# A hybrid decoder layer on eight cores: the decay of each sample's state moved from GpSimd to VectorE

**Profiler page.** One profiled execution on the slowest core, in us unless ns is written; L12 is line 12 of the kernel. 1 busy time (PEld: TensorE's weight loads), 2 busy tenths in 40 slices (PEclk: granted clock), 3 DMA queues, 4 the chain that ended last, 5 costly groups with the idle time before them and its releaser, 6 DMA issues.

```text
span 2049.5 us, 33955 instructions; the slowest of 8 cores (2025.0 to 2049.5 us)
## 1 busy us (share of the span) xinstructions
PE 1771.0 (86%) x12710; PEld 1007.2 (49%) x12868; DVE 770.8 (38%) x1467; ACT 596.8 (29%) x891; POOL 365.4 (18%) x554
## 2 busy tenths in 40 slices
PE   2578888788787699886699998999999989999997
PEld 1235454333333344442344595447844764584464
DVE  1466765437666422417611132112311321141127
ACT  3788552235556301734720000000000000000004
POOL 0000111036566300022102011110201022021100
PEclk9799999898888699997899999999999999999998
DMA  8461346112212586469334236431733264155434
GB/s 217 96 141 53 48 70 108 18 42 73 71 53 73 113 175 132 115 97 140 50 65 69 40 66 96 83 67 27 110 67 63 42 104 79 25 74 103 72 83 175
DMA packets 72413, 173.94 MB, mean 85 GB/s; under 512 B 10528, under 2 KB 19488, under 8 KB 68640
## 3 DMA queue, kind: packets, MB, share of 16 engines
q0 software_dynamic: 55616, 111.24, 34.1%
q1 hardware_dynamic: 15632, 59.87, 9.1%
q10 hardware_dynamic: 1008, 0.67, 0.1%
HBM read 263.58 MB, written 21.42 MB: 139 GB/s over the span
## 4 chain that ended last, share of the span: by engine, by line
PE 66%; ACT 9%; DMA 8%; issue 8%; DVE 7%; POOL 1%; ACTq 0%; DVEq 0%; POOLq 0%; SPq 0%
PE ps L472 55%; DMA wu<-w_up 3%; PE ps L629 2%; PE ps L617 2%; ACT xn L1059 2%; PE ps L644 2%; DMA gn<-gnorm 2%; DMA vc_b<-cv 2%; DVE cacc L1530 1%; PE ps L690 1%; PE ps L689 1%; DVE rden L1884 1%; DMA wblk<-cmk 1%; ACT cacc L1090 1%; ACT L1062 1%
## 5 line engine op out<-in xcount | busy, mean ns | idle before, releaser
L472 PE MATMUL ps<-mixT,wg 128*128 128x512 bf16 (+1 forms) x2074 | 349.3, 320 | 20.8 <-DMA wu<-w_up 17.5
L472 PE MATMUL ps<-mixT,wu 128*128 128x512 bf16 (+1 forms) x2068 | 342.7, 316 | 2.3
L1423 ACT ACTIVATE sg<-ps 128x512 f32<-128x512 f32 x132 | 62.4, 473 | 879.9 <-PE ps L472 876.3
L1460 DVE TENSOR_TENSOR aT<-sg,ps 128x512 bf16<-128x512 f32 x132 | 70.2, 532 | 590.0 <-PE ps L472 589.5
L472 PE MATMUL ps<-wd,aT 128*128 128x256 bf16 x2432 | 271.0, 273 | 4.8 <-DVE aT L1460 3.7
L472 PEld LDWEIGHTS ps<-mixT,wg 128*128 128x128 bf16 x2112 | 162.9, 99 | 190.2 <-issue 28.7
L472 PEld LDWEIGHTS ps<-wd,aT 128*128 128x128 bf16 x2432 | 235.6, 98 | 32.5 <-issue 5.7
L472 PEld LDWEIGHTS ps<-mixT,wu 128*128 128x128 bf16 x2112 | 161.3, 98 | 166.1
L1460 DVE TENSOR_TENSOR resid<-resid,ps 128x256 f32<-128x256 f32 (+1 forms) x344 | 156.8, 463 | 175.1 <-PE ps L472 172.5
L472 PE MATMUL ps<-wblk,mixT 128*128 128x512 bf16 (+1 forms) x563 | 127.5, 384 | 2.2 <-ACT mixT L1261 1.5
L1530 DVE SCALAR_TENSOR_TENSOR cacc<-cbuf,cw,cacc 128x512 f32<-128x512 f32 x132 | 99.1, 751 | 73.0 <-ACT cacc L1090 63.2
(11 more groups left out here) (300 smaller groups left out, 2063.2 us busy)
## 6 DMA issues: line engine op xcount, KB each, us to landing
wg<-w_gate POOLq DMA_DIRECT2D x88, 256.0 KB, 7.6
wu<-w_up POOLq DMA_DIRECT2D x88, 256.0 KB, 11.2
wd<-w_down POOLq DMA_DIRECT2D x50, 320.0 KB, 6.0
xin<-xo SPq DMA_DIRECT2D x8, 1024.0 KB, 6.1
h0f<-sssm SPq DMA_DIRECT2D x16, 512.0 KB, 4.7
s_ssm<-h0f SPq DMA_DIRECT2D x16, 512.0 KB, 2.9
wblk<-w_out POOLq DMA_DIRECT2D x16, 512.0 KB, 14.8
xin<-xo SPq DMA_DIRECT2D x32, 256.0 KB, 8.9
```

What stands on the lines that cost most here:

```text
L472: i = pe.matmul(out, lhsT=lhs[k], rhs=rhs[k], start=(k == 0), stop=(k == n - 1))
L1423: act.activation(out=sg[k % 2][:, 0:gsz], in_=bank(B.of[('fg', n, c2, gi)])[:, 0:gsz], func=AF.Silu).then_inc(*sig('act.sg', n, c2, gi))
L1460: dve.tensor_tensor(out=out, in0=in0, in1=in1, op=op).then_inc(*sig(*(mark or ('dve.step',))))
```

**Starting point.**

| | before |
|---|---|
| median of 3 runs | 2050.34 us (2049.93 to 2220.76) |
| the profiled execution: time, span of its slowest core | 2050.63 us, 2049.5 us |
| spans of the eight cores | 2025.0 to 2049.5 us |
| busy share of the span: TensorE, VectorE, ScalarE, GpSimd | 86%, 38%, 29%, 18% |
| the eight chunks on the slowest core, 436 to 690 us: busy us of the same four | 200.6, 160.4, 145.7, 141.8 |
| mean granted TensorE clock in that stretch | 0.83 of full speed |

**Task.**

```python
def step(h, inp):
    st, dec = inp
    return h * dec[..., None, None] + st, h      # new state, state before

# y_off reads the state before the step:
y_off = jnp.einsum('bclgn,bcgrpn->bclgrp', cr, h_starts) * jnp.exp(cs)[..., None]
```

**Modification.** The product of a sample's state with its decay, one operation on 128 x 1024 f32, leaves GpSimd's order of a chunk. VectorE does it in `dve_hn`, right ahead of the sum of the first half. GpSimd keeps one wait for `decr` ahead of the chunks.

```diff
     def dve_hn(s, g):
         hg = h0f[s % NH][:, g * 512:(g + 1) * 512]
-        dve.wait_ge(*at('pool.hm', s))
+        if g == 0:
+            h = h0f[s % NH]
+            dve.wait_ge(*at('act.sm', 'h0T', s))
+            dve.wait_ge(*at('act.sm', 'decr'))
+            tt(heads(h, 16), heads(h, 16), bc(decr[:, s, :].unsqueeze(2), [128, 16, 64]), ALU.mult)
+            vchain()
         dve.wait_ge(*at('pe.sm', 'sst', s, g))
         tt(hg, hg, bank(B.of[('sst', s, g)]), ALU.add, 'dve.sm', 'hn', s, g)
...
-    def pool_hm(s):
-        h = h0f[s % NH]
-        pool.wait_ge(*at('act.sm', 'h0T', s))
-        if s == 0:
-            pool.wait_ge(*at('act.sm', 'decr'))
-        ptt(heads(h, 16), heads(h, 16), bc(decr[:, s, :].unsqueeze(2), [128, 16, 64]), ALU.mult, 'pool.hm', s)
-
...
         pool_hbf(0)
-        pool_hm(0)
-        pool_hm(1)
+        pool.wait_ge(*at('act.sm', 'decr'))
...
             pool_rcs(c + 1)
-            if c < 7:
-                pool_hm(2 * c + 2)
-            else:
+            if c == 7:
                 pool.wait_ge(*at('pe.z', 0, 7))
                 load_w('wo0')
             pool_ya(c)
-            if c < 7:
-                pool_hm(2 * c + 3)
```

**Predicted.** The prediction took the chunks as bound by a chain through two shared PSUM banks, not one busy engine. 16 x 1.22 = 19.5 us, less one hidden product, left 18.3 us: 2050.3 + 18.3, about 2069 us, range 2058 to 2079 us.

**After the run.** New time over old: 1.0172, so slower.

| | before | after |
|---|---|---|
| median | 2050.34 us (5 runs, 2049.93 to 2292.00) | 2088.68 us (5 runs, 2087.46 to 2220.19) |
| ratio, with its 95% interval | | 1.0172 (1.0139 to 1.0206) |
| the profiled execution: time, span of its slowest core | 2050.63, 2049.5 us | 2087.46, 2086.2 us |
| the eight chunks, from the first to the ninth `cbm` product | 241.1 us | 278.6 us |

The account below looks back on a forecast made before the run.

Parts of the forecast that it names:

- The chain runs through the sums, so each product on VectorE delays TensorE.: Eight chunks: a chain through two shared PSUM banks passes VectorE's state sum twice per chunk; products ahead of it add delay.
- 16 x 1.22 us, less one hidden in the first chunk, 18.3 us.: VectorE ahead of the sums: 19.5 us of products on the chain; 1.92 us idle in the first chunk hides one.
- Less contention shortens the gating product, off the path.: VectorE's gating product: from 1.85 towards 1.22 us, no gain because its successor waits 0.35 us for TensorE anyway.
- Freeing GpSimd gives nothing.: GpSimd in the chunks: removing 16 products of 1.90 us gains nothing, as none stands in the chain.
- 18.3 us is the whole loss, and about 2069 us the time.: Whole kernel: 2050.3 + 18.3, about 2069 us, 0.9% slower; within 2% had chance 0.91.
- The range's lower end, 2058 us: Whole kernel: the fast end of the range, reached if half of the added VectorE products are hidden.
- The rival, VectorE's idle time takes in the products and less contention gains 5 us.: Eight chunks: gating product falls 0.6 us each on the path, new products hidden, about 2045 us; no separate chance given.

**Why the direction was right and the size wrong.**

The main cause: the decay stands on VectorE directly ahead of two sums that TensorE waits for in every chunk. The chunks became 37.5 us longer, 241.1 to 278.6 us, in two parts of like size. TensorE's waits for these sums grew by 19.9 us, and TensorE's own products took 16.8 us longer because its granted clock fell from 0.84 to 0.78.

- *The chain runs through the sums, so each product on VectorE delays TensorE.* Right. With eight of the sixteen products on VectorE in a place where it was idle, the kernel took 0.9994 of the time of before (0.998 to 1.0008). With the same eight joined to the sum it took 1.0075 (1.0049 to 1.0101).
- *16 x 1.22 us, less one hidden in the first chunk, 18.3 us.* Nearly right as a delay. The product took 1.22 us in the median and the sum 0.17 us more to follow it; one product was hidden as foreseen; the waits grew by 19.9 us. That 1.22 us was the right price is luck in part. It was read as the undisturbed time of VectorE's gating product on 128x1024 f32, but the one product that took 1.22 us is the single one on 64x1024; of the eight on 128x1024 seven took 1.85 us and one 2.95 us.
- *Less contention shortens the gating product, off the path.* It did not get shorter: 1.85 us in the median before and after, and with the decay left out altogether. So the decay on GpSimd was not what lengthened it. The sum carried nothing for it, so this cost the forecast nothing.
- *Freeing GpSimd gives nothing.* Right: with the decay left out on both engines, the time was 1.000 of before (0.999 to 1.001).
- *18.3 us is the whole loss, and about 2069 us the time.* This is the step that failed. The sum priced the delay and took TensorE's own work as fixed. The time was 2088.7 us, and the range ended at 2079 us. The missing term is 16.8 us of TensorE running at the lower of its two levels (1.2 instead of 2.4 GHz) behind a wait that the product made longer. The rows for it were in the trace of before: the same score product took 0.39 us in one place of a chunk, at a granted clock of 1.00, and 0.60 us in another, behind a wait of 3.49 us, at 0.50. It was not asked what a second long wait would do. The range's lower end, 2058 us, is also a little under its own reason: half of 16 products of 1.22 us gives 2060 us.
- *The rival, VectorE's idle time takes in the products and less contention gains 5 us.* It did not happen: the gating product stayed at 1.85 us. VectorE's idle time is there, but it lies ahead of other operations than the sums where the product was put.

The clock's part was tested by itself. With idle products that keep TensorE at work in its waits, the clock of the chunks was 0.97 in the kernel before and in the changed one. The change then cost 17.0 us of the chunks instead of 37.5 us, and TensorE's own products took alike in both, 171.2 and 172.1 us. It was also found at one wait. With only the even samples' products joined, the one ahead of the segment product, the chunks lost 29.0 us, of which 10.2 us were waits and 17.9 us longer TensorE products. With only the odd ones they lost 11.0 us, nearly all wait (9.9 us). The odd samples' wait stood at 3.5 us in the kernel before, and the clock already fell behind it. The even samples' wait stood at 0.34 us, and the clock held; at 1.61 us it fell.

The Trainium skill's page "TensorE: Matmul & The Clock Gate" (section "HAM oscillation — how this bites in real kernels") describes a kernel whose waits for a DMA between groups of products throttle the array again, so that each next group starts at the low clock. Here the wait is for VectorE, and the traces agree in the main: the score products behind it went from 0.39 to 0.61 us. In the first of the eight chunks of core 3 the clock fell only after the first of them.

**What to carry to other kernels.**

An operation put ahead of something that TensorE waits for costs its own time, and may cost as much again in TensorE's clock where a short wait becomes a long one: look how long the products behind the wait take now, and how long the same products take behind a long wait elsewhere in the same trace. A place that costs nothing is found by VectorE's idle time in the timeline, not by its busy share: the same product was free ahead of an operation that waited 2.47 us for ScalarE. Two waits that grow by the same amount need not cost the same, so price each place by itself.

**What the runs showed of the hardware.**

- TensorE's clock fell behind a wait of 1.61 us and held behind one of 0.34 us at the same place of a chunk, with the same products before it. On core 3 it was back at the upper level by the end of the next group of `wz` products in seven of the eight chunks (1.89 to 3.22 us for the group), and in one only behind it (3.60 us).
- The length of a wait alone does not decide. In the kernel before with its waits filled, six chunks of core 0 had a wait of 1.60 to 1.72 us near their start. Behind it the score products stayed at 0.39 us in four chunks and went to 0.60 us from the third product on in two.
- A higher clock is not always time. The kernel before with its waits filled ran its chunks at 0.97 instead of 0.84, and they were 2.1 us shorter out of 241.1 us; TensorE waited 10.1 us for VectorE in a place where it had not waited before.
- GpSimd's cast of the prompt's state took 1.37 us in the median instead of 1.04 us where it started while VectorE's new product was running; with the decay left out it took 1.04 us again. VectorE's product took 1.22 us in the median all the same. The Trainium skill's page "SBUF — State Buffer" (section "Who interferes with whom") says that a VectorE operation with both inputs in SBUF contends with GpSimd's reads, and that the order of issue decides who is blocked. The traces agree: VectorE's product had started first (590.86 against 591.60 us on core 0), and the cast was the one to take longer. No run showed time lost by it.
